# Casting the high half of each weight unit three units ahead instead of four

**Profile.** How to read it: one execution, slowest core, us unless ns; L and a number is a source line. 1 busy time by engine, 2 the same in 40 slices (tenths; PEclk the granted TensorE clock), 3 DMA queues, 4 the chain that set the end, 5 groups by cost and what they waited for, 6 DMA issues and landing times.

```text
span 893.0 us, 17111 instructions
## 1 busy us (share of the span) xinstructions
PE 855.1 (96%) x6910; PEld 825.7 (92%) x6910; DVE 635.3 (71%) x1066; ACT 496.7 (56%) x910; POOL 99.3 (11%) x113
## 2 busy tenths in 40 slices
PE   5988999999999999999999989999999999999996
PEld 4976779999899999999999989999999998999996
DVE  5845755895499776868688886776888549576563
ACT  6434445665545746454666663554577457556541
POOL 0000007540102000000030430000202030000001
PEclk9999999999999999999999999999999999999999
DMA  9721343354358897969767755555656336665431
GB/s 359 252 71 48 108 128 116 119 157 135 111 166 279 289 344 243 331 244 343 245 203 238 246 158 165 189 185 194 186 156 192 105 101 212 254 213 173 144 110 48
DMA packets 46989, 168.75 MB, mean 189 GB/s; under 512 B 5168, under 2 KB 6320, under 8 KB 46784
## 3 DMA queue, kind: packets, MB, share of 16 engines
q1 hardware_dynamic: 46448, 165.08, 56.2%
q10 hardware_dynamic: 464, 2.59, 0.8%
HBM read 166.60 MB, written 1.05 MB: 188 GB/s over the span
## 4 chain that ended last, share of the span: by engine, by line
PE 86%; DVE 8%; ACT 3%; issue 2%; DMA 1%; SPq 0%; POOL 0%; DVEq 0%; ACTq 0%
PE bank L183 85%; DVE wl L222 3%; DVE raw L210 1%; DMA raw<-in_ws 1%; PE bank L186 1%; DVE h L210 1%; SPq L180 0%; DVE B1l L222 0%; DVE B1l L210 0%; ACT wh L192 0%; ACT L198 0%; DVE nm L216 0%; DVE sP L222 0%; ACT B1h L189 0%; ACT th L189 0%
## 5 line engine op out<-in xcount | busy, mean ns | idle before, releaser
L222 DVE TENSOR_TENSOR wl<-raw,wh 128x1024 fp32r<-128x1024 f32 x259 | 323.1, 1260 | 18.6 <-ACT wh L192 17.5
L192 ACT CAST wh<-raw 128x1024 fp32r<-128x1024 f32 x259 | 269.3, 1047 | 110.4 <-PE bank L183 81.4
L183 PE MATMUL bank<-XAh,wl 128*128 128x256 f32 (+1 forms) x896 | 258.0, 288 | 7.4 <-ACT vM L192 2.0
L183 PE MATMUL bank<-XAh,wh 128*128 128x256 f32 (+1 forms) x896 | 251.1, 280 | 0.0
L183 PE MATMUL bank<-XAl,wh 128*128 128x256 f32 (+1 forms) x896 | 250.8, 280 | 0.0
L183 PEld LDWEIGHTS bank<-XAh,wl 128*128 128x128 f32 x896 | 169.2, 189 | 12.1 <-issue 3.2
L183 PEld LDWEIGHTS bank<-XAh,wh 128*128 128x128 f32 x896 | 169.2, 189 | 0.1
L183 PEld LDWEIGHTS bank<-XAl,wh 128*128 128x128 f32 x896 | 169.0, 189 | 0.0
L183 PE MATMUL bank<-B1h,wl 128*128 128x256 f32 (+1 forms) x464 | 131.4, 283 | 1.3 <-DVE B1l L210 1.3
L183 PE MATMUL bank<-B1h,wh 128*128 128x256 f32 (+1 forms) x464 | 130.3, 281 | 0.0
L183 PE MATMUL bank<-B1l,wh 128*128 128x256 f32 (+1 forms) x464 | 130.2, 281 | 0.0
(11 more groups left out here) (247 smaller groups left out, 1299.4 us busy)
## 6 DMA issues: line engine op xcount, KB each, us to landing
raw<-in_ws SPq DMA_DIRECT2D x307, 512.0 KB, 4.3
bias<-in_bias ACTq DMA_DIRECT2D x1, 1536.0 KB, 9.9
h<-in_xt SPq DMA_DIRECT2D x4, 272.0 KB, 4.6
out<-h SPq DMA_DIRECT2D x4, 256.0 KB, 2.4
C<-in_cst SPq DMA_DIRECT2D x1, 800.0 KB, 8.3
crow<-in_crow ACTq DMA_DIRECT2D x1, 512.0 KB, 12.8
wT<-in_wt SPq DMA_DIRECT2D x1, 512.0 KB, 5.8
bS<-in_bs SPq DMA_DIRECT2D x1, 512.0 KB, 6.6
```

Source lines behind the costliest of these rows:

```text
L183: return self.real.matmul(*a, **k)
L192: return self.real.copy(*a, **k)
L222: return self.real.tensor_tensor(*a, **k)
```

**Starting point.**

- median of three runs: 895.58 us (894.87 to 896.68)
- profiled execution: 894.87 us, span in the profile 893.0 us
- TensorE busy: 855.1 us, 96% of the span
- VectorE busy: 635.3 us, 71%
- ScalarE busy: 496.7 us, 56%
- GpSimd busy: 99.3 us, 11%
- granted TensorE clock: 0.994 of full speed

**Computes.**

```python
a = rms_norm(h, norm_mix)
(q_na, k_na, v_na, q_hg, z_f, z_b, i_hg, g_hg, gate_na, gate_hg) = split_cols(a @ w_in)
y_na = neighbourhood_attention(...) @ w_na_out
y_hg = hgrn2_branch(...) @ w_hg_out
h = h + (sigmoid(gate_na) * y_na + sigmoid(gate_hg) * y_hg) @ w_o
m = rms_norm(h, norm_mlp)
h = h + square(relu(m @ w_up)) @ w_down
h = rms_norm(h, norm_final)[:, N_META:]
```

```python
# layer "even"
h, gate_res = ada_modulate(x, c, norm_g, ada_w, ada_b)
a, u, v, gate = split(h @ in_w)
y = concat([pool_mixer(a), spatial_gating(u, v)]) * silu(gate)
x = x + gate_res * (y @ out_w)
# layer "odd"
gq, gk, gv, glr, sq, sk, sv, gate = split(h @ in_w)
y = concat([rmsnorm(gla(gq, gk, gv, log_a)), stick_breaking(sq, sk, sv)]) * silu(gate)
x = x + gate_res * (y @ out_w)
```

**Modification.** The constant `LEAD` goes, and ScalarE's casts run `AHEAD` = 3 units ahead of TensorE's unit. So position j holds on ScalarE the cast for unit j+3, the same unit whose subtraction stands on VectorE at position j. The first four casts at the start of the kernel stand where they stood. Numbers of lines fall by one.

```diff
 NSPLIT = 5
 AHEAD = 3
-LEAD = 4
...
             def feed_for(j):
-                for i, u, it in feed.until(j + 1 + LEAD):
+                for i, u, it in feed.until(j + 1 + AHEAD):
                     if it[0] == "m":
                         e.wait_ge(*landed(i))
                         if u >= NSPLIT:
...
                 if k in (1, 5):
-                    feed_for(k // 4 - LEAD)
+                    feed_for(k // 4 - AHEAD)
...
                 if k in (1, 5):
-                    feed_for(2 + k // 4 - LEAD)
+                    feed_for(2 + k // 4 - AHEAD)
```

**Effect.** The edit cost 3.8% of the run time.

The changed kernel takes 929.83 us (median of four runs, 929.15 to 931.01) against 896.13 before: a ratio of 1.038 with a 95% interval of 1.0362 to 1.0397. The prediction named 926, with a range of 905 to 938. The profiled execution took 929.95 us, its span is 928.1, 35.1 longer than before, at a granted clock of 0.976 in place of 0.994.

The account below looks back on a forecast made before the run. TensorE, busy 855.1 of 893.0 us, was taken as the bound. Terms 1.8 + 4.5 + 7.6 + 2.1 + 7.8 + 3.1 = 26.9, with the clock 30.3, on 894.87 gave 925.2, named 926 for the median; range 905 to 938.

Parts of the forecast that it names:

- What the change removes: Feed casts on ScalarE: most of the 81.4 us of waiting for TensorE's buffer release goes, given no gain, with one exception.
- rival C: Whole kernel faster, 892 us: ScalarE no longer held by TensorE's release, and 2.98 us of idle time reaches TensorE; chance 0.03.
- The exception in the stage odd: VectorE at 665.18: 2.98 us idle behind a cast waiting for TensorE goes, so 2.9 us of delay is absorbed.
- The price of a position: VectorE's subtraction, waiting for the cast at its own position, starts 1.6, 1.2, 0.7, 0.6 or 0 us later.
- the entrance: Start of stages even and odd: a cast standing behind r or rsB makes VectorE 2.1 us later.
- The two stops: TensorE stops 7.6 us at aP in stage even and 7.8 us at gk in stage odd.
- The term behind the stage even: From 500 to 531 us: one position of 1.6 and half a us, 2.1 us in all.
- The clock: Granted clock dips after the two pauses of almost 8 us: 1.7 each, 3.4 us in sum, range 0 to 5.
- The smaller terms: Kernel start 1.8 us, out projections of block 1 4.5, end of the odd layer's gate (gd) 3.1.
- The three signs of being wrong: Bank stops under 4 us, VectorE's idle before wl under 35 us, or new stops in stages given 0.
- B: Whole kernel unchanged at 895.6 us: TensorE has the same work and ScalarE's 44% free time swallows waits; chance 0.04.
- D: Stages behind the banks: VectorE stays behind, each position adds 0.6 to 1.6 us to TensorE, slower than 938; chance 0.06.

**Why the prediction was right, and where it was not.**

**What bounds it.** Shown. TensorE's pauses are the time, and VectorE's lateness reaches it through banks and evictions.

**What the change removes.** ScalarE's wait for TensorE went from 81.4 to 35.1, and was worth nothing: with it back (four buffers) the time is the same. That rules rival C out, with its step of 2.9 us. The exception in the stage odd was right in size and **wrong in its cause**. I wrote that 2.9 us of VectorE's idle time would be absorbed because the cast ahead of XAh no longer waits for TensorE. The kernel with four buffers has that wait in its program and lacks the idle time. VectorE is 9 us late by then, and TensorE has long ended the unit: lateness alone fills an idle time that hung on another engine.

**The price of a position.** Predicted 1.6, 1.2, 0.7 and 0.6 from rows of before. The waits after are 1.52, 1.11, 0.85 and 0.53. What the prediction priced is how much later the subtraction starts, and by that the positions cost 1.60, 1.21, 0.64 and 0.61, the entrance 2.08 of 2.1. The wait of 0.85 holds 0.3 of idle time that used to stand ahead of the token. Summed on VectorE the stage even is 512.19 - 493.95 - 9.49 = 8.75 us late at its last eviction, 8.8 predicted; the stage odd 704.45 - 673.65 - 22.04 = 8.76, 8.6 predicted (9.49 and 22.04 are what TensorE had lost ahead of each stage). The two stops follow as 7.6 and 8.0.

**The term behind the stage even** (500 to 531 us, 2.1) is **right in size and wrong in cause**. I gave it to positions of its own. The kernel with the lead changed in stage even alone has the 2.0 us at unit 148, the kernel with all but the stages even and odd doesn't. It is a part of stage even's loss that TensorE pays later. On VectorE, ga stands at 540.85 in the first of these, 15.2 later than before, while TensorE's unit 139 is 13.1 later:

```profile
540.85 0.75 DVE L209 SCALAR_TENSOR_TENSOR ga<-th,bank 128x256 f32<-128x256 f32 x2 [1.12 <-ACT th L188]
```

The trace of that kernel shows where VectorE falls further behind: at the subtractions of units 141 and 143, which didn't wait in the kernel before. The second one's cast stands behind ScalarE's vn, which itself waits for TensorE's banks:

```profile
510.39 1.93 DVE L221 TENSOR_TENSOR wl<-raw,wh 128x1024 fp32r<-128x1024 f32 x1 [3.46 <-ACT wh L191]
...
517.38 1.49 DVE L221 TENSOR_TENSOR wl<-raw,wh 128x1024 fp32r<-128x1024 f32 x1 [2.77 <-ACT wh L191]
```

```profile
513.18 0.38 ACT L191 COPY vn<-bank 128x256 f32<-128x256 f32 x1 [1.87 <-PE bank L182]
514.61 0.37 ACT L191 COPY vn<-bank 128x256 f32<-128x256 f32 x1 [1.05 <-PE bank L182]
```

So the late casts of the last positions and TensorE's own lateness behind the stop both have a part. How much is either's is open; no run parts them.

**The clock** is the term that was mis-sized: 3.4 predicted, 2.6 + 2.1 = 4.7 measured behind the two stops. The first dip begins within the stop and lasts until 518, longer than the one from which I took 1.7. In the same execution the clock also fell in unit 24 (1.5) and behind unit 65 (1.6), where the prediction has nothing. That makes 7.8 us of clock, above the 5 that bounded the term; these two come in some executions and not in others. The windows of TensorE after show 0.50 within the stop and 0.89 as the dip ends:

```profile
510.00:512.00 2.00, 0.00 (x0) 0.50 0.70 172
512.00:514.00 2.00, 1.29 (x6) 0.50 0.92 324
514.00:516.00 2.00, 2.00 (x11) 0.50 0.76 279
516.00:518.00 2.00, 2.00 (x12) 0.50 0.03 12
518.00:520.00 2.00, 2.00 (x17) 0.89 0.49 104
```

The Trainium skill (TensorE: Matmul & The Clock Gate, What's actually happening) calls the throttled state the default that activity lifts; these windows agree, with 0.50 while TensorE stands still and a rise only once it works again.

Two more dips are new and cost next to nothing, behind the stops for ga (3.10 us) and gd (2.67 us):

```profile
549.20:552.50 3.30, 3.30 (x18) 0.50 0.46 129
774.50:777.80 3.30, 3.30 (x15) 0.50 0.25 53
```

At both places TensorE next waits for VectorE anyway. Its pause ahead of the matmul on vn was 1.53 us before and is 0.20 after the dip. At unit 217 it still waits 0.73 for gd, whose eviction on VectorE is 2.87 us late by the positions alone.

**The smaller terms.** The start: 0.70, 0.61 and 0.53 us at units 6, 10 and 23, 1.8 as predicted. The table's 2.1 has small shifts beside them. The out projections 4.3 where changed alone, 4.5 predicted; gd 2.9 against 3.1. The MLP and the stages where I gave 0 have 0. The three signs of being wrong that the prediction named didn't come: the stops at the banks are 6.8 and 7.9 us, VectorE's idle time before wl is 139.2, and no stop is new where it gave 0.

**Rivals.** B had by its side the Trainium skill (Perfetto Trace Analysis, Identifying the Most-Contended Engine), which has the engine with the highest occupancy optimized first. As advice on what to improve the rule stands, but the order of an engine that is 56% busy cost 3.8%, and the measurement decides. D didn't come: nothing was lost between the named places.

**What to carry to other kernels.**

When two engines handle an item one after the other and both also exchange results in between, leave the second at least one turn behind the first. At the same turn the pair becomes a chain, and the price of a turn can be read from the trace before the change: the end of the last result that the first engine waits for, plus its operation, less the time at which the second stood ready. Add these prices over a stretch where the second engine has no gap, subtract the margin at the next bank once, and look in the trace what the granted clock did behind pauses of that length. Where TensorE next waits for the same engine anyway, such a dip costs little.

**What the runs showed of the hardware that was not expected.**

The clock falls after short pauses in some executions and not in others, of the same instructions. TensorE pauses 1.52 to 1.55 us ahead of unit 24 in each kernel here. In the kernel before the clock stayed at 1.00 behind it, in the changed kernel's first trace it fell, and in the first trace of the kernel with two subtractions put off, whose program is that of the kernel before up to unit 63, it fell as well. TensorE's windows behind this pause, before, changed, and two put off:

```profile
133.00:137.00 4.00, 3.98 (x34) 1.00 0.41 115
```

```profile
136.00:139.00 3.00, 3.00 (x17) 0.52 0.51 153
```

```profile
135.00:139.00 4.00, 4.00 (x23) 0.57 0.39 115
```

Each such dip of 3.4 us costs 1.3 to 1.6 us where nothing else holds TensorE, and a handful of pauses can have one. Single runs of the kernel before lie between 892 and 900 us on the later chips, and their mean granted clock goes with it, from 0.998 at 892 to 0.989 at 900. So a change of 2 us needed the trace beside the times. Behind stops of 5.4 to 7.9 us the clock fell every time, in nine of nine, and so it did behind those of 2.7 and 3.1 us for gd and ga, in nine of nine. Behind the pause of 2.38 us for gna, which comes wherever the out projections have lead three, it fell in three traces of five. There it cost nothing: with the out projections changed alone the clock is at 0.50 from 249.2 to 252.5, in the changed kernel it stays at 1.00, and from unit 50 to 58 TensorE loses 3.8 us in both, as it waits for VectorE in between.
